# A denser schedule for the side work of an attention stage: ten-item row blocks, column steps over items 93 to 127, earlier x tiles

**Profile.** The page is one execution under the profiler, slowest core; times in us unless marked ns, Lnnn a source line. Parts: engine busy times, 40 slices in busy tenths (PEclk is TensorE's granted clock), DMA queues, the critical chain, the costliest instruction groups (busy, mean ns, idle before and its releaser), DMA issues.

```text
span 1064.9 us, 17173 instructions; the slowest of 8 cores (1053.9 to 1064.9 us)
## 1 busy us (share of the span) xinstructions
PE 967.0 (91%) x6032; PEld 483.6 (45%) x6032; DVE 473.9 (44%) x854; ACT 398.4 (37%) x648; POOL 212.3 (20%) x166
## 2 busy tenths in 40 slices
PE   2259998889888779999999999999999999999998
PEld 1124444555555644444444544444444444444443
DVE  1127755565566752222225654343434344343433
ACT  3156887565665742222226751111111111111110
POOL 3004224000000013444324453010601060000000
PEclk9979999989999789999999999999999999999999
DMA  9986826658595583110109872040404030000113
GB/s 182 178 146 131 184 68 115 127 109 175 115 159 159 161 139 59 40 40 20 40 14 235 287 159 98 0 80 1 158 1 66 15 119 1 1 1 20 70 70 158
DMA packets 61347, 103.90 MB, mean 98 GB/s; under 512 B 4304, under 2 KB 40272, under 8 KB 61264
## 3 DMA queue, kind: packets, MB, share of 16 engines
q0 software_dynamic: 31856, 32.25, 22.2%
q1 hardware_dynamic: 29408, 70.56, 19.8%
HBM read 122.45 MB, written 12.58 MB: 127 GB/s over the span
## 4 chain that ended last, share of the span: by engine, by line
PE 80%; DMA 7%; ACT 4%; DVE 4%; issue 3%; another core or an unknown queue 1%; POOL 0%; SPq 0%; DVEq 0%; ACTq 0%; POOLq 0%
PE ps_all L661 21%; PE ps_all L645 21%; PE ps_all L550 10%; PE ps_all L623 5%; PE ps_all L509 4%; PE ps_all L429 4%; DMA arena<-w_ada 3%; DMA arena<-x 3%; PE ps_all L595 3%; PE ps_all L592 3%; PE ps_all L433 2%; PE ps_all L470 2%; ACT arena L743 2%; PE ps_all L571 1%; PE ps_all L534 1%
## 5 line engine op out<-in xcount | busy, mean ns | idle before, releaser
L645 PE MATMUL ps_all<-arena 128*128 128x512 bf16 x1024 | 223.6, 379 | 0.0
L661 PE MATMUL ps_all<-arena 128*128 128x512 bf16 x1024 | 223.5, 379 | 0.0
L813 ACT ACTIVATE arena<-ps_all 128x512 f32<-128x512 f32 x128 | 76.3, 597 | 336.1 <-PE ps_all L645 334.4
L661 PEld LDWEIGHTS ps_all<-arena 128*128 128x128 bf16 x1024 | 100.4, 98 | 120.7
L645 PEld LDWEIGHTS ps_all<-arena 128*128 128x128 bf16 x1024 | 100.0, 98 | 120.5
L1059 DVE SCALAR_TENSOR_TENSOR arena<-ps_all,arena 128x512 bf16<-128x512 f32 x128 | 88.4, 691 | 139.9 <-ACT arena L813 139.9
L1075 DVE TENSOR_TENSOR arena<-ps_all,arena 128x512 f32<-128x512 f32 x128 | 88.5, 692 | 121.3 <-PE ps_all L661 121.3
L550 PE MATMUL ps_all<-arena 128*128 128x512 bf16 x512 | 116.3, 380 | 0.0
L1159 POOL TENSOR_TENSOR arena<-arena 128x1024 bf16<-128x1024 f32 x32 | 75.2, 2362 | 117.0 <-PE ps_all L661 73.4
L743 ACT ACTIVATE arena<-ps_all 128x1280 bf16<-128x1280 f32 (+1 forms) x64 | 77.4, 1210 | 47.6 <-PE ps_all L470 42.7
L429 PE MATMUL ps_all<-arena 128*128 128x512 bf16 (+1 forms) x288 | 69.1, 386 | 18.0 <-DMA arena<-w_in 15.0
(11 more groups left out here) (110 smaller groups left out, 995.9 us busy)
## 6 DMA issues: line engine op xcount, KB each, us to landing
arena<-x SPq DMA_DIRECT2D x50, 512.0 KB, 8.0
arena<-w SPq DMA_DIRECT2D x32, 512.0 KB, 3.8
arena<-w_ada POOLq DMA_DIRECT2D x12, 1024.0 KB, 13.3
arena<-w POOLq DMA_DIRECT2D x32, 256.0 KB, 9.5
out<-arena SPq DMA_DIRECT2D x16, 512.0 KB, 2.7
arena<-w_in POOLq DMA_DIRECT2D x14, 512.0 KB, 24.9
scr_rows<-arena SPq DMA_DIRECT2D x32, 128.0 KB, 2.7
arena<-scr_rows SPq DMA_DIRECT2D x16, 256.0 KB, 2.9
```

The costliest lines, as they stand in the source:

```text
L645: ins = e.matmul(bank(n % 4), lhsT=W1q[qt % 2][:, kc, fc * 128:(fc + 1) * 128], rhs=h2T[:, kc, tb * 512:(tb + 1) * 512], start=(kc == 0), ...
L661: ins = e.matmul(bank(4 + n % 4), lhsT=aTq[i % 2][:, fc, tl * 128:(tl + 1) * 128], rhs=W2q[qt % 2][:, fc, hc], start=(fc == 0), stop=(fc = ...
L813: e.activation(out=sqf[n % 2], in_=bank(n % 4), func=AF.Square).then_inc(s_sqf)
```

**Timings so far.**

| what | value |
|---|---|
| time, median of 3 runs | 1070.56 us (1070.12 to 1073.34) |
| profiled execution, its own time | 1066.59 us |
| its span on the slowest core | 1064.9 us |
| TensorE busy | 967.0 us (91%) |
| VectorE, ScalarE, GpSimd busy | 473.9, 398.4, 212.3 us |
| value matmuls L571, first and last start | 185.8 and 389.3 us |

**Reference program.**

```python
h = _rmsnorm(x, norm1_w) * (1 + scale1) + shift1
q, k, v, u, g_a, g_b = split(h @ w_in + b_in)
y_na = neighbourhood_attention(rms(q), rms(k), v, rpb) @ w_na_out   # 8 x 16 window, 64 x 64 grid
y_fn = real(fft2(u over positions, group channels)) @ w_fn_out + b_fn_out
merged = sigmoid(g_a) * y_na + sigmoid(g_b) * y_fn
x = x + gate1 * (merged @ w_o)
h2 = _rmsnorm(x, norm2_w) * (1 + scale2) + shift2
x = x + gate2 * (square(relu(h2 @ w_mlp_in)) @ w_mlp_out)
```

**Change tried.** A row block takes ten items in place of eleven, so block M starts at item 2 + 10M. The 33 column steps go over items 93 to 126 in place of 102 to 127. The weight steps F start at item 64 in place of 73. The issue order of x tiles on SyncE has two more tiles ahead of the first rows written out, so each later tile is asked for one block sooner. The transposes of a finished attention row pair come at its successor's item 3 in place of 6.

```diff
     for M in range(8):
-        b = 2 + 11 * M
+        b = 2 + 10 * M
...
-        for t, h, at in ((0, 0, 1), (0, 1, 3), (1, 0, 7), (1, 1, 9)):
+        for t, h, at in ((0, 0, 1), (0, 1, 3), (1, 0, 6), (1, 1, 8)):
...
-        for t, e, at in ((0, 0, 6), (0, 1, 7), (1, 0, 11), (1, 1, 12)):
+        for t, e, at in ((0, 0, 6), (0, 1, 7), (1, 0, 10), (1, 1, 11)):
             fill[b + at].insert(0, ("X", M, t, e))
         if M < 7:
             fill[b + 5].append(("T", M + 1, 0))
-            fill[b + 10].append(("T", M + 1, 1))
+            fill[b + 9].append(("T", M + 1, 1))
...
-        fill[102 + 26 * i // 33].append(("Z", k1))
+        fill[93 + 35 * i // 33].append(("Z", k1))
     for r in range(8):
-        fill[73 + 3 * r].append(("F", r))
+        fill[64 + 3 * r].append(("F", r))
...
-        if it < 128 and it % 8 == 6 and it >= 8 or it == 127:
+        if it < 128 and it % 8 == 3 and it >= 8 or it == 127:
...
-                if h == 6 and lp > 0:
+                if h == 3 and lp > 0:
                     att_tp(lp - 1)
...
-                if h == 6 and lp > 0:
+                if h == 3 and lp > 0:
                     att_out(lp - 1)
...
-            for n in range(18, 24):
+            for n in range(18, 26):
                 x_in(n)
...
-                for n in (24 + 2 * M, 25 + 2 * M):
+                for n in (26 + 2 * M, 27 + 2 * M):
                     if n < 34:
                         x_in(n)
```

**Forecast.** TensorE was taken as busiest in the row part, ScalarE and VectorE as nearly full in the column part. 4.5 us off, 0.2 and 3 on, about 2 off for idle time: 3.3 less, 1067.3 us; range 1061 to 1072.5.

**Effect.** The kernel now needs 0.75% more time.

The changed kernel took 1078.95 us, the median of 5 runs, beside 1073.34 us for the kernel before, also 5 runs; the ratio is 1.0075 with an interval of 1.0055 to 1.0094. It is slower by about 8 us, where 1067.3 us and a gain were forecast. The medians hold a disturbed run each, the ratio leaves them out. The profiled execution took 1080.68 us, with a span of 1079.0 us on core 1, against 1066.59 and 1064.9 us on core 0 before.

The account below looks back on a forecast made before the run.

Parts of the forecast that it names:

- I count 2 to 3 us on TensorE for both: Row part: cost of fewer items between written rows and F, for the first F weight and the second pair.
- the strongest way to a slower kernel: F weight steps: waits grow to 6 us each and stop TensorE for most of it, giving 1075 us.
- the 1 us of the first column step: Start of the column part: it asks for values of item 95 at item 93, perhaps 1 us.
- The second pair of F weights: F loads in the row part: one item where it had three, counted within the 2 to 3 us on TensorE.
- The x tiles: ScalarE's 5.6 us wait for two x tiles: taken for gone, 4 to 5 us on the path.
- The moved items: Eight attention items from row to column part: 4.6 us out, 4.8 us back as exponentials, nearly a wash.

**Why the prediction was wrong.**

- **The main cause.** The F steps, in which VectorE combines a weight that SyncE loads, were moved to one item behind the rows whose write-out stands ahead of that load in SyncE's queue, where four items lay before. VectorE waited 14.7 us for these weights in the mean of the cores, 2.0 us before, and TensorE stood 12.5 us behind it on the slowest core. With the F steps alone put back to items 68 to 85 the changed kernel took 0.9962 of the time before in place of 1.0075. With the F steps alone moved up in the kernel before, to the same short distance, that kernel took 1.0084.

- **The step that failed: "I count 2 to 3 us on TensorE for both, as VectorE runs some items ahead."** The prediction took the longer wait for the F weights as mostly hidden by VectorE's lead over TensorE. The wait was seen, and its growth was named as the strongest way to a slower kernel (1075 us), but the sum had 3 us on, with the 1 us of the first column step either in these or left out, and where the F steps stand came to 9.8 us of the attention stage. Two things were wrong in it. First, the lead was small and did not last: in the changed kernel VectorE stopped for 9.93 us, TensorE ran on for about 3 us, and then waited as long for the 2.8 us of steps that VectorE had to make up, so it stood 9.78 us. In the kernel before, 1.1 of 2.1 us had come through, so the lead hid about 1 us there, and with the F steps alone moved up in that kernel 4.93 of 6.22 us came through. The second pair of F weights was also misread: four items lay ahead of it before, not three.

- Second, the time that the load takes to land has no term in the prediction. It rose from 6.1 to 11.5 us in the mean of the cores, since the load was now asked 11.5 us behind the first of GpSimd's gate weights and not 20.2. With the gate weights held back until the column steps the same load landed in 3.9 us, and the first column step came 8.6 us sooner. GpSimd's request hangs on a step that the diff does not touch, so it stayed at its item while the F load moved up to it.

- The Trainium skill, page "Trainium Kernel Development and Optimization", section "Key Constraints", says that DMAs issued from SyncE, ScalarE and GpSimd all run on the same 16 DMA engines and interleave. The traces are in line with it: the first F load took from 3.09 us with GpSimd's loads out of the way to 16.71 us with them right ahead.

- **The x tiles: right, a little too large.** 4.5 us were taken off. Asking for them sooner, alone, in the kernel before gave 0.9968, 3.4 us. The size was read from one core with 5.6 us of waiting; the mean over the cores was 2.9.

- **The moved items: near a wash, on the wrong side of it.** The prediction took 4.6 us and 2 us of idle time out of the row part and put 4.8 us back behind it. The changed kernel with later F steps has an attention stage of 199.8 us, the kernel before with only x sooner 196.9: 2.9 us on, with longer F waits in the former (9.9 us against 2.6) as a part of it. The row part and the light stretch got 3.9 us shorter (160.0 to 156.1 us up to the first column step), the column part 6.8 us longer (36.9 to 43.7 us). In whole runs the two kernels do not differ (0.9962 and 0.9968): this part gained nothing, and its 2.9 us of the stage do not show there.

- Taken one after the other, these kernels lead from 200.2 to 209.6 us of the stage: 3.3 off for x, 2.9 on for the moves, 9.8 on for where the F steps stand.

- How the loss divides between the short distance and the meeting with the gate weights: neither alone gives all of it. With the F steps put back the load still took 11.8 us in the mean, and the loss was gone. With the F steps moved up in the kernel before, the load took 5.9 us, as long as before, and the stage grew by 6.5 us, the kernel by 0.84%. By these two, an estimate across two schedules, some 6.5 of the 9.8 us come from the distance at the old landing time and some 3.3 from the longer landing. With the gate weights out of the way the stretch up to the first column step was within 1.4 us of that with the F steps put back (157.5 against 156.1 us), though the distance was short; but their transfer then held up the column loads, and the kernel took 1.0091 of the time before.

- What is not settled: the changed kernel's slowest core also spent 680.4 us behind its last value matmul, where the cores before spent 673.9 to 675.6, and its granted clock was 0.97 to 0.98 from 500 to 700 us; the changed kernel with F steps, F loads or gate weights moved spent 673.3 to 676.0 there, so what made this longer stays open. The earlier transposes of attention rows were not tried alone, nor was the first column step, for which ScalarE stood 4.0 us and TensorE 1.8 us behind it, where 1 us was forecast.

**What to carry to other kernels.**

When a schedule is made denser, look at every transfer whose request stands behind a moved step in a queue: count the steps between its request and its first use, before and after, and take the landing time from the traffic of the new place, not of the old one. An engine that has to wait for such a load in its in-order list passes the wait on once the next engine needs anything that stands behind it. In four kernels here 1.1 of 2.1, 3.4 of 6.3, 4.9 of 6.2 and 9.8 of 9.9 us of one wait on VectorE became a standstill of TensorE: what the lead hides is what the next engine can still do, less what the late engine must make up first. A large transfer that is not needed soon does its harm wherever it meets small ones that are: moving it may only move the wait, as it did here (19.4 us in place of 14.7, or 5.8 us of waits for column loads).

**What the runs showed of the hardware.**

A load of 256 KB by SyncE took 3.8 us in the mean of the eight cores with GpSimd's loads out of the way, 6.1 us when asked 20.2 us behind the first of them, 11.5 us when asked 11.5 us behind, and 16.0 us when asked 2.8 us behind. In the last two it landed 23.0 and 18.8 us after the first of them was asked (14.9 to 24.8 us by core): asking 8.7 us sooner brought it in 4.2 us sooner. In the changed kernel on core 0, 285 to 315 us, the packets by queue (packets, MB, share of the 16 engines) were:

```profile
q0 software_dynamic: 3648, 2.62, 64.9%
q1 hardware_dynamic: 1152, 1.57, 18.2%
```

GpSimd's queue (q0) took 64.9% of the engines' time for 2.62 MB, SyncE's (q1) 18.2% for 1.57 MB. The Trainium skill, page "DMA: Bandwidth & Descriptors", section "Queues, rings and completion order", says that each DMA engine goes round between the queues that have work, one packet at a time; longer landings beside a busy queue are in line with it, though no run here shows the order of the packets.

The long standstill of TensorE was followed by a slow stretch: behind the 9.78 us four matmuls of a side step (L509) took 1.90 us, where they took 1.03 us before it, at a granted clock of 0.52 from 310 to 320 us, close to the lower of its two levels (1.2 of 2.4 GHz).
